# The modulation of layer 0 in eight steps of two feature tiles, with 32-column gate products and the first q tile beside them

### Which function is being tuned?

```python
def _modulate(x, cond, p):
    mod = jax.nn.silu(cond) @ p['w_ada'] + p['b_ada']      # (2048) @ (2048 x 6144), for c_ctx and for c
    shift, scale, gate = jnp.split(mod[:, None, :], 3, axis=-1)
    h = _rmsnorm(x, p['g_pre']) * (1 + scale) + shift
    return h, gate

def _split_proj(h, w_in):                                  # qa, ka, va, za, ga, ba, cq, ..., ic, fc
    points = np.cumsum(SPLIT_SIZES)[:-1].tolist()
    return jnp.split(h @ w_in, points, axis=-1)
```

### Which lines change?

w_ada's shift and scale are packed so that one step of four transfers (1 MB each: four feature tiles by 512 columns) completes shift and scale of two feature tiles; there are eight steps. The four products of a transfer go to four groups of 32 output rows. While step c arrives, step c - 1 is copied, turned, added, and its two tiles are normalised, split and used: by the gate columns (now a weight of 32 columns, plain fp32 products of the unsplit tile, one of four column groups per tile, summed by one product with a 0/1 matrix at the end) and by q. The gate slabs leave the stream, in both layers, and layer 1 too runs gates and q beside its normalisation. The sum of squares of layer 0 moves from GpSimd to TensorE, x comes in four transfers instead of one, w_ada no longer waits behind nor blocks the level masks, and two of the four buffers lie where the wide slabs are held later. ScalarE no longer makes the high parts of two slabs per layer. The wide slabs (the other columns of w_ada) that are fetched ahead of the output projection are asked for one stream slab later, and one turning in the latent stage moves from the eighth to the sixth tile there.

```diff
+NORM_KS = 2
+NORM_STEPS = KT // NORM_KS
...
+        _n = RIDE_AT[(_i - WIDE_SLOTS + 1) * WIDE_KS - 1]
+        _n += 2 if _n % STREAM_HALVES >= OUT_AT else 3
...
-            for i in range(len(ADA_FIRST)):
-                for k in range(KT):
-                    u = i * KT + k
-                    if u >= ADA_SLOTS:
-                        sp.wait_ge(ada_free[u % ADA_SLOTS], u // ADA_SLOTS)
-                    sp.dma_start(ada_slot(u % ADA_SLOTS), io["w_ada"][i, k, :, :]).then_inc(ada_full[u % ADA_SLOTS], 16)
-                if i == 1:
-                    for n in range(RAW_SLOTS):
-                        stream(n)
+            for c in range(NORM_STEPS):
+                for q in range(QUADS):
+                    if c:
+                        sp.wait_ge(ada_free[q], c)
+                    sp.dma_start(ada_slot(q), io["w_ada"][c, q, :, :]).then_inc(ada_full[q], 16)
+                if c < RAW_SLOTS:
+                    stream(c)
+            sp.dma_start(lvl[:, :, :, :], io["levels"]).then_inc(levels_in, 16)
...
-                def group(i, ks):
-                    for k in ks:
-                        u, g = i * KT + k, k % ROW_GROUPS
-                        pe.wait_ge(ada_full[u % ADA_SLOTS], (u // ADA_SLOTS + 1) * 16)
-                        for a in range(2):
-                            last = mm((wa, wb)[i % 2][g * COND_W:(g + 1) * COND_W, a * 512:(a + 1) * 512], cond[:, k, :],
-                                      ada_slot(u % ADA_SLOTS)[:, a * 512:(a + 1) * 512],
-                                      start=(k < ROW_GROUPS), stop=(k >= KT - ROW_GROUPS))
-                        last.then_inc(ada_free[u % ADA_SLOTS], 1)
-                def turned(i):
-                    A.wait("dve", f"rows{i}")
-                    for c in range(ADA_TILES):
-                        at = (i * ADA_TILES + c) * 2
-                        last = mm(pj[0][:, 0, at:at + 2], ada_rows[:, c * P:(c + 1) * P], select, start=True, stop=True)
-                    A.did(last, f"turned{i}")
+                def quad(c, q):
+                    pe.wait_ge(ada_full[q], (c + 1) * 16)
+                    for g in range(ROW_GROUPS):
+                        last = mm(ada_bank(c)[g * COND_W:(g + 1) * COND_W, :], cond[:, q * ROW_GROUPS + g, :],
+                                  ada_slot(q)[:, g * WIDE:(g + 1) * WIDE], start=(q == 0), stop=(q == QUADS - 1))
+                    last.then_inc(ada_free[q], 1)
+                def turned(c):
+                    A.wait("dve", f"rows{c}")
+                    for i in range(WIDE_CELLS):
+                        last = mm(ada_turned(c)[:, 2 * i:2 * i + 2], wide_rows[:, c % 2, i * P:(i + 1) * P], select,
+                                  start=True, stop=True)
+                    A.did(last, f"turned{c}")
                 def gate_cells(ks):
-                    for k in ks:
-                        half, c = divmod(k, CELLS)
-                        if c == 0:
-                            parts_ready(layer0 + half)
-                        N.wait("dve", f"h{k}")
-                        for a in range(2):
-                            hs, o = slice(a * HALF, (a + 1) * HALF), pj[1][:, a, 0:HALF]
-                            mm(o, w_hi[:, half, c, :], h_hi[:, k, hs], start=(k == 0), stop=False)
-                            mm(o, w_hi[:, half, c, :], h_lo[:, k, hs], start=False, stop=False)
-                            last = mm(o, w_lo[:, half, c, :], h_hi[:, k, hs], start=False, stop=(k == KT - 1))
-                        if k == CELLS - 1:
-                            last.then_inc(split_used, 1)
-                    return last
-                if l == 0:
-                    pe.wait_ge(s_init.sems["dve"], s_init.total["dve"])
-                    group(0, range(KT))
+                    N.wait("act", f"u{ks[-1]}")
+                    for a in range(2):
+                        hs = slice(a * HALF, (a + 1) * HALF)
+                        for k in ks:
+                            g = k % ROW_GROUPS
+                            last = mm(pj[1][g * GATE_W:(g + 1) * GATE_W, a, 0:HALF], gate_weights[:, k * GATE_W:(k + 1) * GATE_W],
+                                      u_tile(k)[:, hs], start=(k < ROW_GROUPS), stop=(k >= KT - ROW_GROUPS))
+                    N.did(last, f"gate cells{ks[-1]}")
+                def q_cell(k):
+                    half, c = divmod(k, CELLS)
+                    if c == 0:
+                        parts_ready(layer0 + half)
+                    N.wait("dve", f"h{k}")
+                    for a in range(2):
+                        hs, o = slice(a * HALF, (a + 1) * HALF), pj[0][:, a, 0:HALF]
+                        mm(o, w_hi[:, half, c, :], h_hi[:, k, hs], start=(k == 0), stop=False)
+                        mm(o, w_hi[:, half, c, :], h_lo[:, k, hs], start=False, stop=False)
+                        last = mm(o, w_lo[:, half, c, :], h_hi[:, k, hs], start=False, stop=(k == KT - 1))
+                    if c == CELLS - 1:
+                        last.then_inc(split_used, 1)
                 if l == 0:
                     Q = s_sq[0].body("pe", pe, None)
-                    Q.wait("pool", f"squares{KT - 1}")
-                    Q.did(halved_sums(pj[1], wt(8)), "sum")
-                    group(1, range(4))
-                    turned(0)
-                    group(1, range(4, KT))
-                    group(2, range(4))
-                    turned(1)
-                    group(2, range(4, KT))
-                    Q.wait("act", "rstd")
-                    Q.leave()
-                gate_cells(range(KT // 2))
-                if l == 0:
-                    group(3, range(4))
-                    turned(2)
-                    group(3, range(4, KT))
-                    turned(3)
+                    pe.wait_ge(s_init.sems["dve"], s_init.total["dve"])
+                    pe.wait_ge(const_in, 32)
+                    for k in range(KT):
+                        Q.wait("act", f"square{k}")
+                        for a in range(2):
+                            last = mm(pj[1][:, a, 0:HALF], ones, u_tile(k)[:, a * HALF:(a + 1) * HALF],
+                                      start=(k == 0), stop=(k == KT - 1))
+                        Q.did(last, f"square used{k}")
+                        if k % QUADS == QUADS - 1:
+                            quad(0, k // QUADS)
+                    for c in range(1, NORM_STEPS + 1):
+                        ks = range((c - 1) * NORM_KS, c * NORM_KS)
+                        if c < NORM_STEPS:
+                            if c >= 2:
+                                A.wait("dve", f"rows{c - 2}")
+                            for q in range(2):
+                                quad(c, q)
+                        turned(c - 1)
+                        if c < NORM_STEPS:
+                            for q in range(2, QUADS):
+                                quad(c, q)
+                        if c == 1:
+                            Q.wait("act", "rstd")
+                            Q.leave()
+                            pe.wait_ge(gates_in, 16)
+                        gate_cells(ks)
+                        for k in ks:
+                            q_cell(k)
                     A.note()
                     pe.wait_ge(s_ada.sems["dve"], s_ada.total["dve"])
                     pe.sem_inc(wide_room, 1)
-                last = gate_cells(range(KT // 2, KT))
-                used_and(N, last, layer0 + 2, "gates")
+                else:
+                    pe.wait_ge(gates_in, (l + 1) * 16)
+                    for k in range(KT):
+                        if k % ROW_GROUPS == 2:
+                            gate_cells(range(k - 2, k + 2))
+                        q_cell(k)
+                N.wait("act", "gates copied")
+                for a in range(2):
+                    last = mm(wb_halves[:, a, 0:HALF], group_sum, halves(wt(4))[:, a, :], start=True, stop=True)
+                N.did(last, "gates")
...
+                def gate_group(k):
+                    return k | 1 if l == 0 else k | 3
                 for k in range(KT):
-                    if k == KT // 2:
+                    N.wait("dve", f"mul{k // NORM_KS if l == 0 else k // CELLS}")
+                    N.wait("dve", f"scaled{k}")
+                    if k >= SQUARE_SLOTS:
+                        N.wait("dve", f"h{k - SQUARE_SLOTS}")
+                        N.wait("pe", f"gate cells{gate_group(k - SQUARE_SLOTS)}")
+                    for j, (a, b) in enumerate(((0, CTX), (CTX, TOK))):
+                        N.did(A(u_tile(k)[:, a:b], xo[:, k, a:b], ACT.Identity, bias=mod[:, k, j:j + 1],
+                                scale=mul[:, k, j:j + 1]), f"u{k}" if j else None)
+                    if l == 0 and k % NORM_KS:
                         high(k - 1)
-                    N.wait("dve", f"mul{k // (KT // 2)}")
-                    N.wait("dve", f"scaled{k}")
-                    if k >= 4:
-                        N.wait("dve", f"h{k - 4}")
```

(168 more changed lines are left out.)

26 lines of the change are left out of this document (9 added, 17 removed).

### Where does the old version spend its time?

The page is one execution under the profiler, slowest core; times in us unless marked ns, Lnnn a source line. Parts: engine busy times, 40 slices in busy tenths (PEclk is TensorE's granted clock), DMA queues, the critical chain, the costliest instruction groups (busy, mean ns, idle before and its releaser), DMA issues. The chain is left out here.

```text
span 3163.9 us, 54259 instructions
## 1 busy us (share of the span) xinstructions
PE 2977.5 (94%) x22018; PEld 2754.8 (87%) x22018; DVE 1633.4 (52%) x3142; ACT 773.9 (24%) x1490; POOL 1966.6 (62%) x2363
## 2 busy tenths in 40 slices
PE   6899999999999999999988999999999989999996
PEld 1499889999999898789978999989999989777996
DVE  1257665754443545459866665765444443444112
ACT  1332332311111123320025342331111212233000
POOL 3185554577787771348876654555777868323886
PEclk9999999999999999999999999999999999999998
DMA  8621211233433330136651221122343242102223
GB/s 330 211 72 51 66 54 51 78 102 111 112 113 109 121 117 26 34 110 214 212 184 55 73 61 46 51 66 87 114 114 104 71 144 64 34 26 73 78 79 112
DMA packets 102378, 310.85 MB, mean 98 GB/s; under 512 B 16048, under 2 KB 25392, under 8 KB 100976
## 3 DMA queue, kind: packets, MB, share of 16 engines
q1 hardware_dynamic: 71424, 254.99, 26.0%
q10 hardware_dynamic: 30704, 52.40, 4.9%
HBM read 294.26 MB, written 13.08 MB: 97 GB/s over the span
## 5 line engine op out<-in xcount | busy, mean ns | idle before, releaser
L548 POOL TENSOR_SCALAR w_hi<-raw 128x256 fp32r<-128x256 f32 x1152 | 1014.5, 907 | 1129.4 <-PE projection L644 505.6
L555 POOL TENSOR_TENSOR w_lo<-raw,w_hi 128x256 fp32r<-128x256 f32 x1168 | 902.5, 805 | 6.3 <-ACT w_hi L1181 6.3
L642 PE MATMUL projection<-h_hi,w_hi 128*128 128x320 f32 x2304 | 743.5, 323 | 6.1 <-ACTq L1402 2.0
L644 PE MATMUL projection<-h_hi,w_lo 128*128 128x320 f32 x2304 | 713.9, 310 | 0.0
L643 PE MATMUL projection<-h_lo,w_hi 128*128 128x320 f32 x2304 | 713.7, 310 | 0.0
L597 PE MATMUL projection<-h_hi,w_hi 128*128 128x320 f32 x1984 | 621.2, 313 | 32.3 <-POOLq L562 23.9
L598 PE MATMUL projection<-h_lo,w_hi 128*128 128x320 f32 x1984 | 617.1, 311 | 0.0
L599 PE MATMUL projection<-h_hi,w_lo 128*128 128x320 f32 x1984 | 617.0, 311 | 0.0
L642 PEld LDWEIGHTS projection<-h_hi,w_hi 128*128 128x128 f32 x2304 | 436.6, 189 | 13.7 <-issue 10.4
L643 PEld LDWEIGHTS projection<-h_lo,w_hi 128*128 128x128 f32 x2304 | 436.8, 190 | 0.0
L644 PEld LDWEIGHTS projection<-h_hi,w_lo 128*128 128x128 f32 x2304 | 435.7, 189 | 0.0
(11 more groups left out here) (408 smaller groups left out, 4243.6 us busy)
## 6 DMA issues: line engine op xcount, KB each, us to landing
raw<-in_w_stream SPq DMA_DIRECT2D x276, 512.0 KB, 3.7
wide<-in_w_wide SPq DMA_DIRECT2D x128, 512.0 KB, 3.8
work<-in_w_ada SPq DMA_DIRECT2D x64, 512.0 KB, 4.8
work<-rows ACTq DMA_DIRECT2D x32, 320.0 KB, 4.1
xo<-rows ACTq DMA_DIRECT2D x32, 320.0 KB, 5.9
raw<-in_w_stream SPq DMA_DIRECT2D x16, 384.0 KB, 2.9
xo<-in_x ACTq DMA_DIRECT2D x1, 5120.0 KB, 16.6
work<-in_x ACTq DMA_DIRECT2D x16, 320.0 KB, 5.1
```

Of the source, the lines that this page charges most:

```text
L548: nc.gpsimd.tensor_scalar(w_hi[:, s, cs, :], raw[:, s, cs, :], 1.0, None, ALU.mult).then_inc(split_part, 1)
L555: nc.gpsimd.tensor_tensor(w_lo[:, s, cs, :], raw[:, s, cs, :], w_hi[:, s, cs, :].bitcast(F32), ALU.subtract).then_inc(split_part, 1)
L642: mm(o, w_hi[:, half, c, :], h_hi[:, k, hs], start=(k == 0), stop=False)
L644: last = mm(o, w_lo[:, half, c, :], h_hi[:, k, hs], start=False, stop=(k == KT - 1))
```

### How long did it take before?

| | before |
|---|---|
| median of 3 runs | 3163.81 us (3162.61 to 3167.66) |
| profiled execution | 3165.7 us |
| its span on the core | 3163.9 us |
| TensorE busy | 2977.5 us (94%) |
| GpSimd busy | 1966.6 us (62%) |
| VectorE busy | 1633.4 us (52%) |
| ScalarE busy | 773.9 us (24%) |
| read from HBM | 294.26 MB, 97 GB/s over the span |

### Faster or slower?

The kernel now needs 2.7% less time.

The changed kernel takes 3078.74 us (median of 4 runs, 3073.27 to 3083.62) against 3163.52 us: a ratio of 0.9729, 95% interval 0.971 to 0.9748, or 84.8 us less.

The account below looks back on a forecast made before the run. Where the change acts, the kernel was taken as bound first by w_ada's arrival. From 3163.8 us, 49 us (layer 0) and 14 us (layer 1) were subtracted, later requests counting zero: 3101 us, range 3086 to 3119 us.

Parts of the forecast that it names:

- the term for the latent stages: Latent stages: the later wide-slab requests were put at zero, within 3 us; the new order there got no figure.
- The load of layer 0 becomes bound by the transfers: Start of layer 0: w_ada's products outpace its transfers, so q ends near 124 us instead of 173 us, gaining 49 us.
- The slow rival: Start of layer 0: serial steps of 25 us delay the next transfers, kernel near 3197 us; chance of slower 0.03.
- The size of 48.8 us: Start of layer 0: load ends at 114 us at 385 GB/s, q about 10 us later; gain put at 49 us.
- the gates' work fit beside the remaining projections: Start of layer 0, after q: the gates' scalar chain starts earlier and still fits beside three projections; no separate cost given.
- Layer 1 gains 14 us by running q inside the normalisation: Start of layer 1: q ends about 3 us behind the last high part, a gain of 14 us.
- The later requests of wide slabs count for zero, within 3 us: Wide slabs fetched ahead of the output projection: asking for them later changes the time by zero, within 3 us.

### Why was the prediction right in sign and too small?

The kernel became 84.8 us faster (88.0 us between the two profiled executions), and the main cause is twofold: the starts of the two layers are 58.4 us shorter, the larger part because the products of w_ada now run in four column groups at once, and the latent stages are 34.8 us shorter, because TensorE no longer waits there for weight slabs that stood in the queue behind wide slabs (the other columns of w_ada, whose buffers were not yet free), nor for the norm of cq, one of the latent inputs. Some 6 us were lost again in the mixers. The step that failed is the term for the latent stages: the later requests were put at zero and the new order there had no term at all, and together they brought 34.8 us.

- **The load of layer 0 becomes bound by the transfers: right.** The forecast was that q would end 49 us earlier. Between 40 and 100 us the DMA engines are full (a share of 1.00, 412 GB/s), and TensorE's products of w_ada wait 9.3 us for them. With the four products of a transfer put into one group, everything else equal, all the products of w_ada were busy 89.6 us instead of 34.4 us (94.2 us in the kernel before), the projection k, the next after q, was taken 35.0 us later and the kernel took 3110.53 us. At z, the last projection of this start, one group costs 34.3 us (taken at 206.6 instead of 172.3 us), the larger part of the 48.8 us gained there. The other 14.5 us (206.6 against 221.1 us before) came with the order, the larger transfers and the smaller gate work, which were not taken apart. The Trainium skill, TensorEngine Tiling (Array Packing), section Key Properties, states that different tiles of the array can run weight loads and products in parallel. The trace agrees: over four groups eight products took 1.90 us, 0.24 us each, while in one group a product follows the last after 0.86 us (two records, 0.43 us apart). The forecast had 0.81 us for it, from a row in which products of neighbouring slabs went to other groups and overlapped a little.
- **The slow rival, a serial chain in each step that delays the next transfers' products: did not come.** It was put at 25 us a step; a step took 10.0 us.
- **The size of 48.8 us was met by luck, by two errors that cancel.** The products of the last transfer began at 106.48 us, where the load was put to end at 114 us, because the transfers ran at 412 instead of the 385 GB/s assumed; q ended at 119.0 instead of 173.2 us, and k was taken 54.8 us earlier. But v then came 6 us late, where the forecast had the gates' work fit beside the remaining projections: ScalarE no longer made two slabs' high parts, and GpSimd needed 13.1 us (4.58 and 8.50 us) for a slab that took 6.1 us (3.30 and 2.82 us) when VectorE was quiet. That term was missing. With the high parts of v's slabs on ScalarE, 4.0 us of it came back in layer 0 and 5.6 us in layer 1. The Trainium skill, GPSIMD Engine Reference, section Key points, states that GpSimd shares its SBUF interfaces with VectorE and contends with instructions that have two SBUF inputs. The trace agrees, 8.50 us beside VectorE's scans (recurrences along the tokens) against 2.82 us for the same four operations without them; no run changed VectorE's work alone.
- **Layer 1 gains 14 us by running q inside the normalisation: right up to k, too large at z.** Up to k the gain was 15.5 us (82.2 us ahead at k, 66.6 us ahead at the output tiles before it); the same 6 us at v left 9.6 us.
- **The later requests of wide slabs count for zero, within 3 us: wrong, and with the new order the reason why the time fell below the range.** The step rested on rows of the starts alone, with none of the latent stages, and the moved turning and the moved wait had no term. In the latent stages of the kernel before the queue waited 105.5 us for buffers of wide slabs, GpSimd 14.4 us for slabs of the stream and TensorE 9.3 us for GpSimd, in layer 0 alone; after the change the queue waits 37.1 us there and GpSimd for no slab of the stream. The wait for cq's norm, 3.1 us, moved behind products that hid it. With the requests alone put back the kernel took 3096.53 us and the queue waited 104.4 us again, with the order alone put back it took 3086.51 us, and the kernel before with just these two edits took 3132.39 us, 31.5 us less than without.
- **The waits cost more than their length.** Some 23 us of TensorE's waits (9.3 and 3.1 us in layer 0, 7.3 and 3.0 us in layer 1) are 34.8 us of stretch. After a wait of 3.49 us the products start 0.27 us apart instead of 0.15 us for about 3.3 us, and the granted clock of such windows is 0.91 to 0.96, where it is 1.00 in the changed kernel. In layer 0 these windows make about 14 us at the lower of the two levels (1.2 and 2.4 GHz), which costs about 6 us by estimate: with 12.4 us of waits that is some 18 of the 19.0 us.
- **Not settled:** the mixers of layer 1, 5.4 us longer after the change. In the five profiled executions with the later requests they last 768.1 to 772.2 us, in the two with the earlier ones 764.4 and 765.3 us, so the later requests may cost part of what they bring; no run was made for it.

### What carries over to other kernels?

Every stretch that a diff touches wants its own row of waits: a change named for the start of the layer took 31.5 us out of stages that begin some 770 us later, by requests moved one place in a queue and a wait moved behind products. A request that may wait for its buffer holds up all that stands behind it on that queue, so it belongs where its buffer is already free. A product that fills only 32 output rows should be issued in turn over the four groups, and the price of one is read from the starts of its records within its group, not from a row's total, in which products of other groups may overlap.

### What did the hardware show that was not expected?

Between 40 and 100 us the transfers ran at 399 to 429 GB/s in 1 MB pieces, where 383 GB/s had been the best of the load in 512 KB pieces once the products ran (between 10 and 20 us, while slots were first filled, it was 398 GB/s before and 426 GB/s after). No run changed the size of the pieces alone, so the size is not shown to be the cause. Eight fp32 products over four column groups took 1.90 us, and with one group two products took as long: they start 0.86 us apart there, so four groups did four times the work. In the new load, where TensorE waits a little for its transfers, the granted clock fell too (0.66 between 50 and 60 us, while the transfers ran at 429 GB/s); with one group, busy throughout, it stayed at 1.00 until 140 us. GpSimd's subtraction of two tiles took three times as long (8.50 against 2.82 us) beside VectorE's scans on eight partitions.
